# Pool mixer of layer 1 run tile by tile inside the first FFN piece

### Which function is being tuned?

```python
def multiscale_pool(h, w_grp, ls):          # POOL_WINDOWS = (2, 4, 8, 16), groups of 256 channels
    ...
        win_sum = cs[:, t + 1, gi] - cs[:, lo, gi]
        pooled.append(win_sum / cnt[None, :, None])
    mixed = (pooled - hf).astype(h.dtype)
    y = jnp.einsum("bsgc,gcd->bsgd", mixed, w_grp).reshape(B, S, D)
    return y * ls

def swiglu_ffn(h, w_gate, w_up, w_down):
    return (jax.nn.silu(h @ w_gate) * (h @ w_up)) @ w_down

for i in range(DEPTH):                      # DEPTH = 2
    ...
    x = x + (1.0 + g_m)[:, None, :] * y     # y: convolution (i = 0) or pool (i = 1)
    h = modulate(rms_norm(x, norm_ffn_g[i]), sh_f, sc_f)
    y = swiglu_ffn(h, ffn_w_gate[i], ffn_w_up[i], ffn_w_down[i])
    x = x + (1.0 + g_f)[:, None, :] * y
return rms_norm(x, final_g)
```

### Which lines change?

The mix, the pool matmuls, the residual and the FFN's norm become a list of steps for one tile, `pool_tile_steps(j)`. The list of tile 1 runs ahead of the FFN; those of tiles 2, 3 and 4 are given to `run_interleaved` in piece 0 of the FFN, beside the groups of tiles 1, 2 and 3. As `X` of a tile is now updated before its successor is mixed, its last 16 tokens are kept in `XC`, and the scaling is split in two instructions (16 and 512 tokens). `HS` moves to the memory of `Hb[1]`, the squares go to `Hb[0]`, the second norm's reciprocal to `FT[1]`, and in layer 1 `ft()` rotates over two buffers in place of four.

```diff
--- before.py
+++ after.py
@@ -427,10 +427,11 @@
                 P.ts("dve", DER[:, L, 4, :], mod_vec(L, 5), 1.0, None, ALU.add)
 
         ft_ctr = [0]
+        ft_n = [4]
 
         def ft():
             ft_ctr[0] += 1
-            return FT[2 + ft_ctr[0] % 4]
+            return FT[2 + ft_ctr[0] % ft_n[0]]
 
         RS = FT[0]
         MEAN = FT[1]
@@ -646,7 +647,7 @@
 
         H2 = ACTB
 
-        def ffn(L, tiles, l1_mod=False, final=False, first_prepped=False, all_prepped=False, post_down=None):
+        def ffn(L, tiles, l1_mod=False, final=False, first_prepped=False, all_prepped=False, post_down=None, prep_fn=None):
             gmf = DER[:, L, 3, :]
             shf = mod_vec(L, 3)
             g_f1 = DER[:, L, 4, :]
@@ -713,7 +714,7 @@
                     zb = ti % 2
                     steps = []
                     if p == 0 and ti + 1 < len(tiles) and not all_prepped:
-                        steps = h2_prep(tiles[ti + 1])
+                        steps = (prep_fn or h2_prep)(tiles[ti + 1])
                     if last_piece and finished:
                         steps = steps + post_down(finished.pop(0))
                     groups = gu(j, zb)
@@ -748,54 +749,61 @@
         if stop_after != "A":
             ffn(0, list(range(len(TILES))), l1_mod=True, first_prepped=True)
 
-        def pool_phase():
+        gm1 = DER[:, 1, 0, :]
+        gpool = DER[:, 1, 2, :]
+        RSX = FT[0]
+        Hb1_off = H_off + NCH * 512 * 2
+        HS = [view(Hb1_off + i * 528 * 4, [528], F32) for i in range(2)]
+        XC = view(Hb1_off + 2 * 528 * 4, [NCH, 16], F32)
+        T16 = view(Hb1_off + 2 * 528 * 4 + NCH * 16 * 4, [16], F32)
+        SA = [FT[4], FT[5]]
+
+        def pool_setup():
             derive(1, "mix")
             derive(1, "gate_m")
             derive(1, "ffn")
             derive(1, "gate_f")
             P.dma("pool", PW, pw_d.rearrange("p (g k c) -> p g k c", g=4, k=2), "pw")
-            gm1 = DER[:, 1, 0, :]
-            gpool = DER[:, 1, 2, :]
-            RSX = FT[0]
-            HS = [FT[2], FT[3]]
-            SA = [FT[4], FT[5]]
             t0, n = TILES[0]
-            for s in prep_steps(t0, n, None, None, None, pool_style=True, rs=RSX, rs_off=16):
+            for s in prep_steps(t0, n, None, None, None, pool_style=True, rs=RSX, rs_off=16, sq=Hb[0]):
                 s()
             P.ts("dve", RSX[:, 0:16], RSX[:, 16 + n - 16:16 + n], pv("mask"), None, ALU.mult)
-            for j in range(1, len(TILES)):
-                t0, n = TILES[j]
-                for s in prep_steps(t0, n, None, None, None, pool_style=True, rs=RSX, rs_off=16):
-                    s()
-                for c in range(NCH):
+            P.copy("dve", XC, X[:, :, t0 + n - 16:t0 + n])
+
+        def pool_tile_steps(j, with_h2=True):
+            t0, n = TILES[j]
+            steps = list(prep_steps(t0, n, None, None, None, pool_style=True, rs=RSX, rs_off=16, sq=Hb[0]))
+            for c in range(NCH):
+                def s_mix(c=c):
                     g = c // 2
                     w = POOL_W[g]
-                    eng = "dve"
                     hs = HS[c % 2]
                     mdst = ACTB[:, c, PAD + t0:PAD + t0 + n]
-                    P.stt("dve", hs[:, :16 + n], X[:, c, t0 - 16:t0 + n], gm1[:, c:c + 1], RSX[:, :16 + n],
+                    P.stt("dve", hs[:, 0:16], XC[:, c, :], gm1[:, c:c + 1], RSX[:, 0:16], ALU.mult, ALU.mult)
+                    P.stt("dve", hs[:, 16:16 + n], X[:, c, t0:t0 + n], gm1[:, c:c + 1], RSX[:, 16:16 + n],
                           ALU.mult, ALU.mult)
                     a = hs
                     s_ = 1
                     k = 0
                     while s_ < w:
                         b = SA[k % 2]
-                        P.tt(eng, b[:, s_:16 + n], a[:, s_:16 + n], a[:, 0:16 + n - s_], ALU.add)
+                        P.tt("dve", b[:, s_:16 + n], a[:, s_:16 + n], a[:, 0:16 + n - s_], ALU.add)
                         a = b
                         s_ *= 2
                         k += 1
                     P.stt("dve", mdst, a[:, 16:16 + n], 1.0 / w, hs[:, 16:16 + n], ALU.mult, ALU.subtract)
                     if j == 1:
-                        t = FT[1]
-                        P.tt("dve", t[:, 0:16], a[:, 16:32], pv("pscale", g * 16, 16), ALU.mult)
-                        P.tt("dve", ACTB[:, c, PAD + t0:PAD + t0 + 16], t[:, 0:16], hs[:, 16:32], ALU.subtract)
-                if j + 1 < len(TILES):
-                    t = FT[1]
-                    P.copy("dve", t[:, 16:32], RSX[:, n:n + 16])
-                    P.copy("dve", RSX[:, 0:16], t[:, 16:32])
-            for j in range(1, len(TILES)):
-                t0, n = TILES[j]
-                for g in range(4):
+                        P.tt("dve", T16, a[:, 16:32], pv("pscale", g * 16, 16), ALU.mult)
+                        P.tt("dve", ACTB[:, c, PAD + t0:PAD + t0 + 16], T16, hs[:, 16:32], ALU.subtract)
+                steps.append(s_mix)
+
+            def s_carry():
+                P.copy("dve", T16, RSX[:, n:n + 16])
+                P.copy("dve", RSX[:, 0:16], T16)
+                P.copy("dve", XC, X[:, :, t0 + n - 16:t0 + n])
+            steps.append(s_carry)
+            for g in range(4):
+                def s_mm(g=g):
                     for do in range(2):
                         pp = nb()
                         for kc in range(2):
@@ -804,13 +812,23 @@
                         co = 2 * g + do
                         P.stt("dve", X[:, co, t0:t0 + n], pp[:, :n], gpool[:, co:co + 1], X[:, co, t0:t0 + n],
                               ALU.mult, ALU.add)
-                if stop_after != "P":
-                    for s in prep_steps(t0, n, DER[:, 1, 3, :], mod_vec(1, 3),
-                                        lambda c, t0=t0, n=n: ACTB[:, c, PAD + t0:PAD + t0 + n], sq=Hb[0]):
-                        s()
+                steps.append(s_mm)
+            if with_h2:
+                steps += prep_steps(t0, n, DER[:, 1, 3, :], mod_vec(1, 3),
+                                    lambda c: ACTB[:, c, PAD + t0:PAD + t0 + n], sq=Hb[0], rs=FT[1])
+            return steps
 
         if stop_after not in ("A", "F0"):
-            pool_phase()
+            ft_n[0] = 2
+            pool_setup()
+            if stop_after == "P":
+                for j in range(1, len(TILES)):
+                    for st_ in pool_tile_steps(j, with_h2=False):
+                        st_()
+            else:
+                for st_ in pool_tile_steps(1):
+                    st_()
+
         outs = []
 
         def final_steps(j):
@@ -829,7 +847,8 @@
             return steps
 
         if stop_after not in ("A", "F0", "P"):
-            ffn(1, list(range(1, len(TILES))), all_prepped=True, post_down=final_steps if OPT_FINAL else None)
+            ffn(1, list(range(1, len(TILES))), first_prepped=True, prep_fn=pool_tile_steps,
+                post_down=final_steps if OPT_FINAL else None)
             if not OPT_FINAL:
                 for j in range(1, len(TILES)):
                     for st_ in final_steps(j):
```

### What did one profiled run look like?

How to read it: one execution, slowest core, us unless ns; L and a number is a source line. 1 busy time by engine, 2 the same in 40 slices (tenths; PEclk the granted TensorE clock), 3 DMA queues, 4 the chain that set the end, 5 groups by cost and what they waited for, 6 DMA issues and landing times.

```text
span 1934.8 us, 23065 instructions; the slowest of 8 cores (1928.9 to 1934.8 us)
## 1 busy us (share of the span) xinstructions
PE 1533.1 (79%) x8048; PEld 664.5 (34%) x8048; DVE 854.4 (44%) x1458; ACT 463.1 (24%) x766; POOL 39.2 (2%) x73
## 2 busy tenths in 40 slices
PE   0278999999567689999999988111589999999984
PEld 0143444444223234444444343000133444443331
DVE  0133331220565463334343444888834343344457
ACT  0344311222554651010101102211620111110032
POOL 1000000000000000000000000000000000000000
PEclk9988999999788799999999999555799999999997
DMA  9944440000001305050505023000003030311013
GB/s 179 199 111 68 76 75 1 1 1 1 1 1 27 62 1 102 8 104 6 93 1 93 8 59 63 14 0 0 0 1 65 2 66 1 49 18 32 0 44 130
DMA packets 26287, 85.36 MB, mean 44 GB/s; under 512 B 2240, under 2 KB 10432, under 8 KB 19392
## 3 DMA queue, kind: packets, MB, share of 16 engines
q0 software_dynamic: 16672, 66.59, 20.0%
q1 hardware_dynamic: 9504, 17.30, 2.9%
HBM read 142.08 MB, written 8.39 MB: 78 GB/s over the span
## 4 chain that ended last, share of the span: by engine, by line
PE 64%; DVE 20%; issue 7%; ACT 4%; DMA 3%; DVEq 1%; ACTq 0%; POOL 0%; POOLq 0%
PE ps L182 64%; DVE sb L209 11%; DVE sb L199 7%; DMA sb<-adaw 3%; ACT sb L196 3%; DVE sb L452 2%; ACT L196 1%; DVEq L248 1%; ACTq L248 0%; ACT sb L214 0%; DVE sb L608 0%; DVE sb L204 0%; POOL sb L221 0%; DVEq L236 0%; POOL sb L385 0%
## 5 line engine op out<-in xcount | busy, mean ns | idle before, releaser
L182 PE MATMUL ps<-sb 128*128 128x512 bf16 (+2 forms) x8048 | 1533.1, 346 | 384.5 <-DVE sb L209 160.2
L182 PEld LDWEIGHTS ps<-sb 128*128 128x128 bf16 x8048 | 664.5, 100 | 1252.7 <-issue 626.5
L209 DVE SCALAR_TENSOR_TENSOR sb<-ps,sb 128x512 f32<-128x512 f32 (+3 forms) x544 | 368.3, 693 | 180.5 <-ACT sb L196 88.3
L199 DVE TENSOR_TENSOR sb<-ps,sb 128x512 bf16<-128x512 f32 (+4 forms) x227 | 133.2, 587 | 586.8 <-PE ps L182 539.9
L196 ACT ACTIVATE sb<-ps 128x512 f32<-128x512 f32 (+1 forms) x198 | 109.9, 556 | 824.2 <-PE ps L182 821.3
L196 ACT ACTIVATE sb<-sb 128x512 bf16<-128x512 f32 (+6 forms) x422 | 247.8, 641 | 188.0 <-DVE sb L199 121.8
L199 DVE TENSOR_TENSOR sb<-sb 128x512 f32<-128x512 f32 (+9 forms) x295 | 175.2, 608 | 82.3 <-ACT sb L214 66.3
L196 ACT ACTIVATE sb<-ps,sb 128x512 f32<-128x512 f32 (+3 forms) x103 | 63.4, 616 | 319.5 <-PE ps L182 232.8
L204 DVE TENSOR_SCALAR sb<-sb 128x128 bf16<-128x128 bf16 (+2 forms) x254 | 45.0, 253 | 130.2 <-PE ps L182 129.0
L452 DVE RECIPROCAL sb<-sb 128x512 f32<-128x512 f32 (+1 forms) x23 | 68.7, 2988 | 72.8 <-ACT sb L196 72.8
L196 ACT ACT_TABLE_LOAD x38 | 48.8, 1283 | 123.5 <-PE ps L182 87.3
(11 more groups left out here) (8 smaller groups left out, 1.7 us busy)
## 6 DMA issues: line engine op xcount, KB each, us to landing
sb<-adaw POOLq DMA_DIRECT2D x24, 1024.0 KB, 16.4
sb<-x SPq DMA_DIRECT2D x4, 2048.0 KB, 84.4
sb<-wg POOLq DMA_DIRECT2D x8, 1024.0 KB, 9.5
sb<-wu POOLq DMA_DIRECT2D x8, 1024.0 KB, 12.5
sb<-wd POOLq DMA_DIRECT2D x8, 1024.0 KB, 8.9
y<-sb SPq DMA_DIRECT2D x4, 2048.0 KB, 7.2
sb<-w POOLq DMA_DIRECT2D x4, 1024.0 KB, 41.8
sb<-wg POOLq DMA_DIRECT2D x4, 768.0 KB, 8.4
```

The costliest lines, as they stand in the source:

```text
L182: return self.add("pe", lambda e: e.matmul(out, lhsT, rhs, start=start, stop=stop), ins=[lhsT, rhs], outs=[out], name=name)
L199: return self.add(eng, lambda e: e.tensor_tensor(out, a, b, op), ins=[a, b], outs=[out], name=name)
L209: return self.add(eng, lambda e: e.scalar_tensor_tensor(out, in0, scalar, in1, op0, op1), ins=ins, outs=[out], name=name)
```

### How long did it take before?

| | before |
|---|---|
| time, median of 2 runs | 1936.63 us (1936.37 to 1936.9) |
| the profiled execution: its time, its span on the slowest core | 1936.35 us, 1934.8 us |
| TensorE busy | 1533.1 us (79%) |
| VectorE busy | 854.4 us (44%) |
| ScalarE busy | 463.1 us (24%) |
| mean granted TensorE clock of the cores | 0.909 to 0.915 |

### What was predicted before the run?

VectorE was taken to bound the mixer, TensorE the FFN piece behind. From 1245.4 us, 2 + 17 + 75 + 70 + 70 + 28 = 262 us against 247, 15 us slower: 1952 us expected, 1940 to 1967 in eight cases of ten.

### Faster or slower?

The kernel needs nearly the same time, 0.28% more.

| | before | after |
|---|---|---|
| time, median | 1936.89 us (16 runs) | 1941.88 us (17 runs) |
| ratio to before | | 1.0028 (95% interval 1.0019 to 1.0036) |
| the profiled execution: its time, its span on the slowest core | 1936.35 us, 1934.8 us | 1943.87 us, 1942.3 us |
| VectorE busy, ScalarE busy | 854.4 us, 463.1 us | 858.5 us, 480.4 us |
| table loads of ScalarE | 38 | 50 |

A forecast was written before the change was run, and what follows sets the result against it.

The forecast's parts named there:

- What bounds the stretch: From 1245.4 us: VectorE sets the pace in the pool mixer, TensorE in the first FFN piece; almost nothing leaves VectorE.
- Squares queued behind the FFN's first Silu: Tiles 2 to 4: squares waiting there, with statistics, table load and Sqrt, leave VectorE nearly idle about 10 us each.
- The size: Stretch from 1245.4 us to the end of FFN piece 0: 262 us against 247, so 15 us slower.
- the chain per tile: Tiles 2 to 4, from norm wait through mix, residual and second norm: 70 us each, 75 for tile 2.
- The FFN's VectorE work outside the wait: FFN gating and down-evictions inside each chain of tiles 2 to 4: 8 us.
- Reciprocal and mix: In each chain of tiles 2 to 4: 32.6 us, plus 1 for the split scaling.
- The remainder behind the last chain: Tile 4's gate and up matmuls and two downs: 28 us, a third of 83.6 us.
- Tile 2 costs 5 us more: Tile 2's chain has a whole group of cold matmuls inside it: 75 us against 70.
- Two rotating buffers in place of four: FT's two buffers should cost nothing, as the gate and up banks already allow two groups.
- The strongest way to the other side: VectorE's busy sum, about 207 us, packs without Square and Sqrt waits, 28 us behind it: 1925 us; no separate chance.

### Why was the prediction wrong in size, and right in sign and main mechanism?

The main cause of the outcome: in the new order VectorE's chain for one tile no longer overlaps the preparation of the next. The new per-tile order, run with no FFN matmul beside it, took 1964.75 us against 1936.89 before, so 27.9 us more; hiding three tiles' matmuls of the first FFN piece beside it brings back 22.9 us (1964.75 against 1941.88). The net is 5 us. The largest single part of the cost is the wait for the first norm's statistics: it accounts for 18.2 of the 29.1 us that the traces show for the order, and with the statistics alone issued one tile earlier the kernel took 1923.84 us, 18.0 us less than as changed and 13 us less than before. A smaller part, 6.4 of the 29.1 us, stands in the second norms and goes with the two rotating `FT` buffers in place of four; this is read from the traces and the program, and no run changed the buffers alone.

Point by point:

- **What bounds the stretch: VectorE in the mixer, TensorE in the FFN.** Held. VectorE's busy time there is 175.44 us before and 178.01 us after; no VectorE work went away, as forecast.
- **Squares queued behind the FFN's first Silu leave VectorE nearly idle for about 10 us per tile.** Held in kind. From the last modulated chunk to the reciprocal it measured 9.5, 8.3 and 9.4 us for tiles 2, 3 and 4. It is two waits, not one: in tile 3, 4.34 us for the matmuls of the first FFN group, whose product is next in VectorE's queue, then 4.18 us for squares, statistics, table load and Sqrt. Statistics one tile early removed the second, and two mix steps ahead of that group cut the first to 0.38 us.
- **The size: 15 us slower forecast, 5 us measured (7 us in the two profiled executions). This is the step that missed.** The forecast added up a chain of waits, mix and norms for each tile and a remainder of FFN matmuls behind the last. The mis-sized term is the chain per tile: 75, 70 and 70 us were forecast for tiles 2, 3 and 4, 72.1, 65.9 and 66.7 us measured, 10.3 us less in sum. For tile 3 the wait was 8.3 us, not 10. The FFN's VectorE work outside the wait (three products and eight down evictions) cost 7.1 us, not 8. One product lasts 0.69 us in the trace, but among busy instructions the next one starts 0.60 us after it; the forecast does not say how it came to 8, but the durations of all twelve instructions, at 0.69 us, would make 8.3. Reciprocal and mix took 33.0 us net of FFN work, not 33.6, and the sum of the terms, 69.3, was rounded up to 70. The remainder behind the last chain erred the other way: 31.1 us, not 28. It was taken as a third of the 83.6 us of the first FFN piece before (128 of its 384 matmuls), but that stretch holds only 354 of the weight loads, as the first matmuls of the piece had run ahead of it, under the last norm; 128 parts of 354 are 30.2 us. The time, 1941.88 us, lies in the lower end of the range of 1940 to 1967 us.
- **Tile 2 costs 5 us more because a whole group of matmuls stands inside its chain.** Held: tile 2 took 72.1 us against 65.9 and 66.7 us for the others, and with all four groups issued ahead of the chain's second half the kernel took 1936.59 us, 5.3 us less, and the 4.86 us wait inside the chain was gone.
- **Two rotating buffers in place of four cost nothing.** This missed in the second norms. The five FFN pieces behind do take the same time (441.4 us before, 441.7 us after), but tile 1's eight multiplies take 6.5 us in place of 4.9, with three waits for ScalarE, and tile 2 shows two more waits, of 0.41 and 0.31 us. That makes some 2 us of the loss of 5, an estimate from these waits. With no FFN work beside the chain each of the four tiles lost 1.6 us there. No kernel with the buffers put back alone was run.
- **The strongest way to the other side: VectorE's work packed without the waits for Square and Sqrt, 1925 us.** It did not happen. Its sum rests on a misread number: 206.94 us is VectorE's busy time from 1202.5 us, and from 1245.4 us, where the sum starts, it is 174.65 us (86.20 + 54.24 + 34.21). That the kernel with the statistics issued early took 1923.84 us is luck and does not bear the sum out: it still waits 5.23 us for the first group's product ahead of tile 3, and its stretch takes 233.6 us with VectorE busy for 173.90 us.

The extra table loads (50, not 38) are part of these waits: two per norm, 1.28 us each, for a Sqrt between Silus. They are not what the order costs: with no FFN matmul beside the chain the kernel has 38 loads, as before, and is the slowest. The Trainium skill, page "ScalarE: Activation LUTs", section "What ACT_TABLE_LOAD costs", gives about 1283 ns for the load, and the trace has 1283 ns. It adds about 1380 ns of drain to each switch; in this trace the Sqrt at 1344.36 us starts 0.01 us behind its load, and the load back at 1345.07 us within 0.02 us of the Sqrt's end, so no drain shows here.

### What carries over to other kernels?

When a stage is moved beside another engine's work, list what ran beside it before: a per-tile chain that was overlapped with the next tile's preparation loses that overlap, and only the net of both counts (here 22.9 us gained, 27.9 us lost). Where the move also takes buffers away, look for new waits at every place that uses them, and not only in the longest stage. In a program with one queue per engine, look at what stands ahead of the first instruction of the new chain; issuing a tile's statistics one tile earlier was worth 18 us, more than three times the loss. Price a fully busy engine by the distance from start to start, not by the duration of one instruction.

### What did the runs show of the hardware that was not expected?

With the statistics issued one tile early and two mix steps ahead of the first FFN group, three runs of the kernel took about 1912 us and five 1930.44 to 1933.68 us. In the one of the five that was profiled, cores 6 and 7 were granted a clock of 0.81 from about 1434 to 1577 us; the other six had 1.00 over the same time. In the piece of FFN from 1463.6 to 1550.0 us, TensorE of core 6 was busy for 85.67 of 86.40 us but got through 320 matmul records where core 0 got through 375, and core 6 ended 21 us later (1930.5 and 1909.5 us). The lower level did not follow a dense stretch: from 1240.0 to 1463.6 us TensorE of core 6 was busy for 135.41 of 223.6 us, at a mean clock of 0.75, and the level came when its clock rose from 0.50 at about 1434 us, where core 4's rose to 1.00. The other four runs have no trace, only the lower mean clocks of the same two cores (0.904 to 0.906). In these runs a shorter stretch was thus eaten up by the clock. What brings it on was not tested, and it is not this kernel's alone: in one of 19 repeated runs of the kernel before, cores 6 and 7 ended at 1970.8 and 1970.4 us with mean clocks of 0.892 and 0.893, the others at 1933.0 to 1942.5 us. The Trainium skill, page "TensorE: Matmul & The Clock Gate", Part 1, tells of a peak-current limiter that takes a whole die to 13/16 (81%) of the clock. The level agrees with the 0.81, but cores 4 and 5, on the same die, had 1.00 over the same time and ended at 1907.7 and 1908.8 us.
